# Attention rows turned by a product with a diagonal of reciprocal row sums, and new orders in the mixer

## The edit

- TensorE no longer transposes PQ with the identity. It multiplies each block of PQ with a 128x128 diagonal matrix of the row's reciprocal sums, as an ordinary f32 product, so that the turned blocks come out scaled.
- VectorE makes this diagonal (identity times the reciprocals), one for each row and head, in 4 buffers. The spread over 64 columns, its transposition, ScalarE's copy, and the scaling of the result go; the result is only copied.
- A chunk can be turned only when its whole row has been summed: 3 steps behind the row's last chunk. The product with the values follows 3 steps behind that. PQ gets 10 buffers in place of 4.
- The strings that order the mixer's steps on TensorE, ScalarE and VectorE are new. Of the two strings now given for SyncE the second is in force, the one of before.

```diff
@@ -56,10 +56,11 @@
 LEVELS = 6
 
 
-PE_ORDER = ("aacaabcaaaaaaabaaabaaaaaaaaaaaaaaabababbbaabaaababbbabababab"
-            "abababaababbbabbbb")
-ACT_ORDER = "bbbcbbcbbbaabbbbbaacaaaabbbabbb"
-VEC_ORDER = "bcbbbbbcbabbbbbcabbbbbcbbbbbbbbbbbabbabababbbbbabaab"
+PE_ORDER = ("acaaabacaaabaaabaaaaaaaaaaaaaaaabbbbaabaabaaababbbababababab"
+            "aaabaabaababbbbbbb")
+ACT_ORDER = "bbbcbbbcbabbabbababcaaaabbabbbb"
+VEC_ORDER = "cbbbbbbbbcabbbbcbbabbbbcbbbbbbbbbababababbabbbbbbaab"
+SP_ORDER = "bcbbaabaabaacaab"
 SP_ORDER = "bbcaabbbacaaaaab"
 
 
@@ -1269,7 +1270,7 @@
     attnT = transposed_out(scr)
     AHEAD, SB, TB = 4, 5, 2
     LAG = 3
-    NP, NPT = 4, 14
+    NP, NPT, ND = 10, 14, 4
     BURST = 3
 
     def groups(j):
@@ -1291,11 +1292,20 @@
         return n == count - 1 or chunks[n + 1][:2] != chunks[n][:2]
 
 
+    row_last = {}
+    for n, c in enumerate(chunks):
+        row_last[c[:2]] = n
+    turn_step = {}
+    for n, c in enumerate(chunks):
+        turn_step[n] = max(row_last[c[:2]] + LAG, turn_step.get(n - 1, -1) + 1)
+    turned_at = {m: n for n, m in turn_step.items()}
+
+
     pairs = [(j, g, s) for j in range(NT) for g in range(len(groups(j))) for s in range(groups(j)[g][1])]
     share, row_end = {}, {}
     step, free = 0, 0
     for i, (j, g, s) in enumerate(pairs):
-        step = max(step, place[j, 1, g] + LAG, free)
+        step = max(step, turn_step[place[j, 1, g]] + LAG, free)
         while share.get(step, 0) == BURST:
             step += 1
         share[step] = share.get(step, 0) + 1
@@ -1309,7 +1319,7 @@
         names = [x for n in range(min(AHEAD, count)) for x in ahead(n)]
         for n in range(steps):
             names += ahead(n + AHEAD) if n + AHEAD < count else []
-            names += before(n) + (at(n) if n < count else []) + after(n)
+            names += before(n) + (at(turned_at[n]) if n in turned_at else []) + after(n)
         return names
 
     def none(n):
@@ -1321,7 +1331,7 @@
         for j, g, s in pairs[first:first + share.get(n, 0)]:
             if s == groups(j)[g][1] - 1:
                 out.append(f"PV{j}_{g}")
-        return out + ([f"recT{row_end[n]}"] if n in row_end else [])
+        return out
 
     def max_names(n):
         j, h, g = chunks[n]
@@ -1331,7 +1341,7 @@
         if n < LAG - 1 or n - LAG + 1 >= count or not ends(n - LAG + 1):
             return []
         j, h, g = chunks[n - LAG + 1]
-        return [f"sum{j}_{h}", f"sum_rec{j}_{h}", f"rec_wide{j}_{h}"]
+        return [f"sum{j}_{h}", f"sum_rec{j}_{h}", f"diag{j}_{h}"]
 
     def out_names(n):
         return [f"out_{row_end[n - 1]}"] if n - 1 in row_end else []
@@ -1341,8 +1351,7 @@
     ten_names = KV + VV + in_order(lambda n: [f"S{n}"], pv_names, lambda n: [f"PT{n}"], none)
     vec_names = VV + in_order(max_names, lambda n: sum_names(n) + out_names(n), lambda n: [f"PT{n}"], none)
     vec_names += out_names(steps)
-    act_names = KV + [x for n in range(steps + 1) for x in
-                      ([f"exp{n}"] if n < count else []) + ([f"rec{row_end[n - 1]}"] if n - 1 in row_end else [])]
+    act_names = KV + [f"exp{n}" for n in range(count)]
     pol_names = [f"corner{n}" for n in range(count) if width(n)[1]]
 
     with ExitStack() as ctx:
@@ -1363,9 +1372,7 @@
         sums = sb("sums", [P, NT, 2, 5])
         total = sb("total", [P, 1])
         rec = sb("rec", [P, 1])
-        ones = sb("ones", [P, 64])
-        wide = sb("wide", [P, 2, 64])
-        recb = sb("recb", [P, P])
+        diag = sb("diag", [P, ND, P])
         zero = sb("zero", [P, 64])
         PQ = sb("PQ", [P, NP, 4 * P])
         PT = sb("PT", [P, NPT, 4, P])
@@ -1426,10 +1433,9 @@
             g.memset(sums[:], 0.0).then_inc(setup, 1)
             g.memset(mx[:], -3e38).then_inc(setup, 1)
             g.memset(zero[:], 0.0).then_inc(setup, 1)
-            g.memset(ones[:], 1.0).then_inc(setup, 1)
             g.memset(kT[1][0:32, :], 0.0).then_inc(setup, 1)
             g.memset(qT[1][0:32, :], 0.0).then_inc(setup, 1)
-            g.wait_ge(setup, 6)
+            g.wait_ge(setup, 5)
 
             def turn(t):
 
@@ -1446,7 +1452,7 @@
 
         @block.scalar
         def _(a):
-            a.wait_ge(setup, 6)
+            a.wait_ge(setup, 5)
 
             def turn(t):
                 for n in range(5):
@@ -1454,7 +1460,7 @@
                     wd = min(512, KT * P - 512 * n)
                     a.activation(kT[0][0:NOPE, 512 * n:512 * n + wd], bank[n][0:NOPE, 0:wd], ACT.Copy)
                     t.mark(a.activation(kT[1][64:P, 512 * n:512 * n + wd], bank[n][64:P, 0:wd], ACT.Copy), f"K{n}")
-                for n in range(steps + 1):
+                for n in range(count):
                     if n < count:
                         j, h, gi = chunks[n]
                         wd, corner = width(n)
@@ -1471,21 +1477,13 @@
                             ins = a.activation(PQ[64:P, n % NP, full:wd], b[64:P, full:wd], ACT.Exp, bias=bias[64:P],
                                                scale=SCALE, accum_out=sums[64:P, j, h, 0:1])
                         t.mark(ins, f"exp{n}")
-                    if n - 1 in row_end:
-                        j = row_end[n - 1]
-                        t.w(ten, f"recT{j}")
-                        if j > 0:
-                            t.w(vec, f"out_{j - 1}")
-                        else:
-                            t.w0(vec, last_out)
-                        t.mark(a.activation(recb[:], bank[7][:, P:2 * P], ACT.Copy), f"rec{j}")
 
             engine_loop(a, act, turns, turn)
 
         @block.tensor
         def _(pe):
             pe.wait_ge(latents.sem, latents.done(0))
-            pe.wait_ge(setup, 6)
+            pe.wait_ge(setup, 5)
 
             def scores(t, n):
                 j, h, gi = chunks[n]
@@ -1498,14 +1496,16 @@
 
             def transposes(t, n):
                 wd, corner = width(n)
-                t.w(act, f"exp{n}")
+                j, h, _ = chunks[n]
+                t.w(vec, f"diag{j}_{h}")
                 if n >= TB:
                     t.w(vec, f"PT{n - TB}")
                 if corner:
                     t.w(pol, f"corner{n}")
                 for c in range(0, wd, P):
                     rows = min(P, wd - c)
-                    ins = pe.transpose(bank[SB + n % TB][0:rows, c:c + P], PQ[:, n % NP, c:c + rows], ident[:, :])
+                    ins = pe.matmul(bank[SB + n % TB][0:rows, c:c + P], PQ[:, n % NP, c:c + rows], diag[:, (2 * j + h) % ND, :],
+                                    start=True, stop=True)
                 t.mark(ins, f"PT{n}")
 
             def values(t):
@@ -1529,11 +1529,6 @@
                             if s == k - 1:
                                 t.mark(ins, f"PV{j}_{gi}")
                             yield
-
-            def row_rec(t, j):
-
-                t.w(vec, f"rec_wide{j}_1")
-                t.mark(pe.transpose(bank[7][:, P:2 * P], wide[:].rearrange("p a n -> p (a n)"), ident[:, :]), f"recT{j}")
 
             def turn(t):
                 t.arrived(w_in)
@@ -1565,10 +1560,8 @@
                         scores(t, n + AHEAD)
                     for _ in range(share.get(n, 0)):
                         next(v)
-                    if n in row_end:
-                        row_rec(t, row_end[n])
-                    if n < count:
-                        transposes(t, n)
+                    if n in turned_at:
+                        transposes(t, turned_at[n])
                 for _ in v:
                     pass
 
@@ -1576,7 +1569,7 @@
 
         @block.vector
         def _(v):
-            v.wait_ge(setup, 6)
+            v.wait_ge(setup, 5)
 
             def maxima(t, n):
                 j, h, gi = chunks[n]
@@ -1600,18 +1593,18 @@
                 t.w(act, f"exp{n}")
                 t.do(v.tensor_reduce(total[:], sums[:, j, h, 0:2 + gi], AX.X, ALU.add), f"sum{j}_{h}")
                 t.do(v.reciprocal(rec[:], total[:]), f"sum_rec{j}_{h}")
-                if h == 0:
-                    if j > 0:
-                        t.w(ten, f"recT{j - 1}")
-                    else:
-                        t.w0(ten, f"recT{NT - 1}")
-                t.mark(v.tensor_scalar(wide[:, h, :], ones[:], rec[:, 0:1], None, ALU.mult), f"rec_wide{j}_{h}")
+                row = 2 * j + h
+                if row >= ND:
+                    t.w(ten, f"PT{row_last[(row - ND) // 2, row % 2]}")
+                else:
+                    t.w0(ten, f"PT{row_last[(2 * NT + row - ND) // 2, row % 2]}")
+                t.mark(v.tensor_scalar(diag[:, row % ND, :], ident[:], rec[:, 0:1], None, ALU.mult), f"diag{j}_{h}")
 
             def output(t, j):
-                t.w(act, f"rec{j}")
+                t.w(ten, f"PV{j}_{len(groups(j)) - 1}")
                 if j == 0:
                     t.left(o_out)
-                t.mark(v.tensor_tensor(o_sb[:, j, :], bank[7][:, 0:P], recb[:], ALU.mult), f"out_{j}")
+                t.mark(v.tensor_copy(o_sb[:, j, :], bank[7][:, 0:P]), f"out_{j}")
 
```

(19 more changed lines are left out.)

## What the kernel has to compute

```python
def mla_block_attend(qn, qp, kn, kp, v, qpos, kpos):
    s = jnp.einsum('bqhd,bkhd->bhqk', qn, kn) + jnp.einsum('bqhr,bkr->bhqk', qp, kp)
    s = jnp.where(chunk_mask(qpos, kpos), s.astype(F32) * MLA_SCALE, NEG_INF)
    p = jax.nn.softmax(s, axis=-1).astype(v.dtype)
    return jnp.einsum('bhqk,bkhd->bqhd', p, v)

def mla_prompt(q_nope, q_pe, ckv, kpe, w_ukv, pos):
    kv = jnp.einsum('bsl,lhe->bshe', ckv, w_ukv)
    k_nope, v = kv[..., :MLA_NOPE], kv[..., MLA_NOPE:]
    outs = []
    for i in range(q_nope.shape[1] // QBLK):
        lo, hi = i * QBLK, (i + 1) * QBLK
        outs.append(mla_block_attend(q_nope[:, lo:hi], q_pe[:, lo:hi], k_nope[:, :hi], kpe[:, :hi],
                                     v[:, :hi], pos[lo:hi], pos[:hi]))
    return jnp.concatenate(outs, axis=1)
```

## The kernel as it stood

| | before |
|---|---|
| time, median of 3 runs | 3215.45 us (3214.1 to 3217.09) |
| the profiled execution's own time | 3219.8 us |
| its span in the trace | 3217.8 us |
| PE (TensorE) busy | 2905.5 us, 90% |
| PEld (weight loads of TensorE) busy | 2216.2 us, 69% |
| DVE (VectorE) busy | 1740.2 us, 54% |
| ACT (ScalarE) busy | 970.5 us, 30% |
| turning of PQ, first to last | 1426.9 to 2097.0 us from the span's start |

### One profiled run, no edit

One profiled execution on the slowest core, in us unless ns is written; L12 is line 12 of the kernel. 1 busy time (PEld: TensorE's weight loads), 2 busy tenths in 40 slices (PEclk: granted clock), 3 DMA queues, 4 the chain that ended last, 5 costly groups with the idle time before them and its releaser, 6 DMA issues. The chain is left out here.

```text
span 3217.8 us, 65907 instructions
## 1 busy us (share of the span) xinstructions
PE 2905.5 (90%) x26600; PEld 2216.2 (69%) x26600; DVE 1740.2 (54%) x3821; ACT 970.5 (30%) x2497; POOL 529.4 (16%) x554
## 2 busy tenths in 40 slices
PE   6999999999999999669999898989976999999990
PEld 6888888888888888545555555545544777777770
DVE  1666666666666666648686877822235222222225
ACT  2333333333333333234343434412220111111115
POOL 0000010000000000000000000001112545555540
PEclk9999999999999999779999999999987999999995
DMA  6121111111121211420101010034325999896447
GB/s 195 34 39 37 37 37 37 38 37 38 37 39 37 39 37 37 100 87 2 39 1 36 4 31 6 1 116 131 127 93 203 289 331 336 268 286 174 101 92 248
DMA packets 337224, 310.21 MB, mean 96 GB/s; under 512 B 235200, under 2 KB 290528, under 8 KB 322528
## 3 DMA queue, kind: packets, MB, share of 16 engines
q1 hardware_dynamic: 315424, 238.88, 24.2%
q0 software_dynamic: 21504, 67.13, 9.1%
HBM read 208.12 MB, written 84.42 MB: 91 GB/s over the span
## 5 line engine op out<-in xcount | busy, mean ns | idle before, releaser
L813 PEld LDWEIGHTS mx_bank<-mx_xT,mx_w_in 128*128 128x128 f32 x5168 | 606.7, 195 | 83.9 <-issue 60.5
L813 PE MATMUL mx_bank<-mx_xT,mx_w_in 128*128 128x128 f32 x5168 | 647.9, 283 | 18.0 <-DVEq L280 14.5
L2310 DVE STREAM_TRANSPOSE ex_xT<-ex_x 128x256 f32<-128x256 f32 x256 | 141.6, 611 | 329.6 <-DMA ex_x<-scr_hx,ex_idx 329.6
L1496 PE MATMUL at_bank<-pl_kT,pl_qT 128*128 128x512 f32 (+5 forms) x656 | 289.9, 528 | 2.3 <-issue 2.3
L1468 ACT ACTIVATE at_PQ<-at_bank,at_nms 128x512 f32<-128x512 f32 (+5 forms) x328 | 192.7, 595 | 253.6 <-DVE at_nms L1596 252.1
L2158 POOL DMA_INDIRECT ex_x<-scr_hx,ex_idx x256 | 244.9, 957 | 114.9 <-issue 76.5
L2241 PE MATMUL ex_gate<-pl_wg,ex_xT 128*128 x1024 | 234.2, 382 | 13.7 <-DVE ex_xT L2310 11.5
L2241 PEld LDWEIGHTS ex_gate<-pl_wg,ex_xT 128*128 128x128 f32 x1024 | 195.8, 192 | 68.7 <-issue 45.0
L2265 PE MATMUL ex_down<-pl_wd,ex_hT 128*128 x512 | 230.3, 593 | 1.5 <-ACT ex_hT L2193 1.5
L2241 PE MATMUL ex_up<-pl_wu,ex_xT 128*128 x1024 | 231.6, 380 | 0.0
L1527 PEld LDWEIGHTS at_bank<-at_PT,at_vals 128*64 128x64 f32 (+1 forms) x2208 | 117.7, 137 | 151.6 <-issue 78.1
(11 more groups left out here) (310 smaller groups left out, 4506.5 us busy)
## 6 DMA issues: line engine op xcount, KB each, us to landing
pl_wg<-in_w_eg SPq DMA_DIRECT2D x32, 1024.0 KB, 6.0
pl_wu<-in_w_eu SPq DMA_DIRECT2D x32, 1024.0 KB, 8.9
pl_wd<-in_w_ed SPq DMA_DIRECT2D x32, 1024.0 KB, 13.7
mx_x<-in_x SPq DMA_DIRECT2D x76, 128.0 KB, 3.8
pl_ro_x<-in_x SPq DMA_DIRECT2D x17, 512.0 KB, 4.1
scr_hx<-ro_h SPq DMA_DIRECT2D x17, 512.0 KB, 2.6
scr_acc<-ro_ha SPq DMA_DIRECT2D x17, 512.0 KB, 3.1
co_r<-scr_acc SPq DMA_DIRECT2D x17, 512.0 KB, 5.7
```

Of the source, the lines that this page charges most:

```text
L813: ins = pe.matmul(dst, w_in[:, k, col:col + n], xT[:, k, :], start=(k == 0), stop=(k == KC - 1))
L1496: t.mark(pe.matmul(bank[n % SB][:, 0:wd], qT[h][keys(h), j * P:(j + 1) * P], kT[h][keys(h), k0 * P:k0 * P + wd], start=True, stop=True), f ...
L2310: ins = v.transpose(xT[s][:, :, 32 * h:32 * h + 32], x[s][:, h, :].rearrange("p (i k) -> p k i", k=KC))
```

## Measured

Slower: a run takes 2.7% more time than it did.

| | before | after |
|---|---|---|
| time, median (4 runs each) | 3214.77 us (3213.84 to 3217.09) | 3303.17 us (3302.24 to 3304.82) |
| ratio | | 1.0274, 95% interval 1.0257 to 1.0292 |
| span in the trace | 3217.8 us | 3303.0 us |
| PE busy | 2905.5 us, 90% | 3024.4 us, 92% |
| mixer: start to the attention's first product | 1406.1 us | 1380.2 us |

The kernel became 2.74% slower, 88 us. By stage in the traces this is -26 us in the mixer, +112.5 us in the attention, and -1 us behind it: +85 us of span. The two ends of the attention are read from the instructions of two tiles: TensorE's products that read the latents, and the store of the results.

What follows compares the result with a forecast made beforehand. TensorE was taken to set the attention's pace, busy 137.4 of 150 us. The terms +120 -15 -20 +8 -3 = +90 us gave 3305 us, with a range of 3265 to 3345 us.

Steps and rivals of the forecast that it cites:

- The price of the product: Attention, TensorE: an ordinary f32 product costs some 0.11 us more than a transposition on each of 1104 blocks, about +120 us.
- waits that were there already: Attention, TensorE: waits for the exponentials (22.8 us before the turning) and idle time in small rows absorb extra work, -20 us.
- if the product had run at the pace of the transposition: Attention, strongest way to the other side: product leaves one record, only savings stay, about 3190 us; chance of faster 0.05.
- the forecast's own terms (-15, +8 and -3 us): Removed transpositions of the sums -15 us, later turning in the attention's 4 turns +8 us, new mixer orders -3 us.
- The rest of the attention: Attention beside the product's price: transpositions of the sums removed, perhaps -15 us, and later turning, +8 us.
- the transpositions of the sums that go: Attention, TensorE: 68 transpositions go with their waits (15.3 us for 46, overlaps included), perhaps -15 us.
- the late turning: Attention: turning later lengthens the start and end of each of 4 turns by a few steps, +8 us.
- The mixer: Mixer, TensorE busy 385.8 of 400 us: new orders can win at most some 45 us, taken as -3 us.
- the main term: Attention, TensorE: the f32 product's extra record on each of 1104 blocks, about +120 us.

## Looking back

### Why the prediction was right in its total, and where two of its steps missed

The time rose from 3214.8 to 3303.2 us, where 3305 us was forecast. **The main cause is that an ordinary f32 product of a block costs TensorE twice the time of its transposition.** TensorE bounds the attention, and it turns 1104 blocks there. As transpositions they leave 1104 records, as products 2208, and four blocks take 0.89 to 1.00 us in place of 0.43 to 0.49 us. With only the transposition put back (which leaves the softmax unnormalised), the changed kernel took 3205.0 us; with only the product put into the kernel before, that took 3314.5 us. In both pairs the attention differs by 99 to 100 us.

Point by point:

- **The price of the product: right in its mechanism and net.** It was read from the record counts and from the nearest row of that shape, the value projection (16.4 us for 144 records, 0.228 us for a product), as +120 us of work, of which 20 us would vanish in waits that were there already. The two pairs of runs give 129 to 130 us more of busy time and 29 to 31 us less of idle time, so 99 to 100 us net: each term was 10 us short, and the two errors cancel. The 22.8 us of idle time before the turning, which the forecast put down to the exponentials, hold 18.8 us of waits for them. And if the product had run at the pace of the transposition, the forecast's own terms (-15, +8 and -3 us) would give 3205 us and not the 3190 us that it names.
- **The rest of the attention: missed, by some 17 us.** The forecast set -15 us for the transpositions of the sums that go, and +8 us for the late turning: together -7 us. The new schedule with the old transposition made the attention 10 us longer than the old schedule with the same strings (709.5 against 699.1 us). All of it is idle time: TensorE was busy 638.4 us in the one and 638.3 us in the other, though 68 small transpositions are gone. What the removed chain gave back and what the late turning cost were not measured apart. But where a turn loses is visible. The start of the first turn with the transposition in the new schedule, TensorE's timeline:

```profile
1397.89 5.36 PE L1494 MATMUL at_bank<-pl_kT,pl_qT 96*128 96x128 f32 x16 [0.56 <-issue]
1406.31 0.33 PE L1507 MATMUL at_bank<-pl_at_ident,at_PQ 128*128 128x128 f32 x1 [3.06 <-DVE at_diag L1600]
```

and the same place in the kernel before:

```profile
1424.68 2.20 PE L1496 MATMUL at_bank<-pl_kT,pl_qT 96*128 96x128 f32 x10 [0.56 <-issue]
1426.92 0.33 PE L1508 MATMUL at_bank<-pl_at_ident,at_PQ 128*128 128x128 f32 x1
```

Before, the first block was turned at once, between the first scores. Now TensorE has made the scores of eight chunks, and the next thing in its program is the first turning, for which it waits 3.06 us until the sum of the row and the diagonal are there. In this schedule the first turning comes 25.0 us after the turn's first product, as starts in the trace show for three of the 4 turns, instead of 20.5 us. At the end of a turn the last result comes 17.2 us after the last scores instead of 11.0 us. The last scores come 3.4 us earlier, so that a turn of 173.9 us (schedule before, new strings) becomes one of 176.7 us. The forecast saw this cost and sized it at 2 us a turn; what it credited for the removed transpositions does not show in the sum of the two.
- **The mixer: missed, by 23 us.** The forecast took -3 us from a bound of 45 us, which was TensorE's idle time. But most of the gain lay in its busy time: over 15 whole tiles it fell by 23 us (1127.4 to 1104.4 us) for the same work, and the idle time by 5.9 us. The new strings alone brought the kernel from 3219.1 to 3191.8 us on one chip, ratio 0.9916, and the attention starts 26 us earlier. A tile takes 75.9 us instead of 77.9 us. One part of it is the clock. In the kernel before, TensorE waits twice in a row for the same tile's steps, and the granted clock falls behind it. The timeline of TensorE there, and behind it busy times in two stretches (length, then PE, PEld, DVE, ACT, POOL, the granted clock as a share of 2.4 GHz, DMA share, GB/s):

```profile
388.71 0.43 PE L854 MATMUL mx_bank<-mx_kp,mx_sel 128*64 128x128 f32 x2 [1.46 <-ACT mx_kp L700]
389.62 0.80 PE L858 MATMUL mx_bank<-mx_sq,mx_rmsw 128*128 128x128 f32 x2 [0.48 <-DVE mx_sq L1069]
```

```profile
389.40:391.00 1.60, 1.38 (x6) 1.39 (x7) 1.53 (x5) 0.00 (x0) 0.00 (x0) 0.54 0.20 30
391.00:393.00 2.00, 2.00 (x12) 2.00 (x11) 1.93 (x6) 0.47 (x1) 0.00 (x0) 0.52 0.33 51
```

TensorE waited 1.46 us and then 0.48 us, and from 389.5 to 392.9 us the clock stood at its lower level, 1.2 GHz instead of 2.4 GHz. By the trace's record of the clock there were 30.7 us of such stretches between 100 and 1280 us before, and none after. Three traces share the old strings: with 20.5, 30.7 and 34.1 us of such stretches the attention started at 1401.1, 1406.1 and 1408.7 us. That is 7.6 us for 13.6 us of them, more than the half that a clock of half the speed can take, so these starts hold differences in waits as well. An estimate of the clock's share is at most half of 30.7 us, some 15 us. The other 11 us or more of the 26 us lie in shorter waits and in busy time that no run took apart.
- **That the total came within 2 us is luck:** the two misses nearly cancel, +17 us in the schedule and -23 us in the mixer. Either of them alone would have left the time inside the range of 3265 to 3345 us, as the main term held.

The rule on precision in the Trainium skill fits the cause: "FP8 and Floating Point Precision", section "TensorE Precision Notes", says that a true FP32 product makes four passes through the array. The trace agrees: scores of 512 columns leave two records and take 0.86 us (in the changed kernel they start at 1741.78 us and the next product at 1742.64 us), 1.68 ns a column, which is four cycles of 2.4 GHz. The Trainium skill, "TensorE: Matmul & The Clock Gate", section "Terms", calls the transpose mode of loads and products four times faster for FP32; here the transposition was twice as fast as the product (0.43 to 0.49 us against 0.89 to 1.00 us for four blocks), and the measurement decides.

### What to carry to other kernels

A transposition and a product with a diagonal look alike in the code, but in f32 the second cost TensorE twice the time here: before scaling is folded into it, count the records of the two kinds of instructions in the trace and multiply the difference by the blocks. Folding saves only what it removes on the bounding engine, here 68 small turnings, and it costs on 1104. A scaling that needs a whole row's sum also delays everything behind it by a row, and each refill of the pipeline pays for that: here the first turning came 4.5 us later in a turn, and the last result 6.2 us later behind the last scores. And idle time is no bound on what a new order can win, as part of the busy time can be work at a slow clock.

### What the runs showed of the hardware that was not expected

- A busy share close to one hides a slow clock. Over 15 tiles of the mixer TensorE was busy 97% of the time both before and after, and yet the same work took 1127.4 us of busy time before and 1104.4 us after. Some of its busy time before was spent at the lower clock, as behind the two waits at 387 to 389.6 us.
- The late schedule did not cost clock. With the new strings and the transposition the granted clock over the attention is 0.97 in the old schedule and 0.97 in the new one.
- The pieces added up nearly without interplay: 100 us for the operation in either schedule, 27 to 29 us of earlier start for the strings with either attention (1406.1 to 1379.5 us, 1408.7 to 1380.2 us).
